# A new order of work for each engine in a hybrid sparse attention layer

### Which function is being tuned?

```
h = rms_norm(x, norm_g);  proj = h @ w_in
q_a, c_kv, q_idx, k_idx, w_idx, z_a, q_b, k_cmp, v_cmp, k_slc, v_slc, k_win, v_win, g_b, z_b = split(proj)
kv_a = rms_norm(c_kv) @ w_kv_up
score = sum_h w_idx[h] * relu(q_idx[h] @ k_idx.T * 64**-0.5), causal
sel   = top_k(score, 256)
o_a = softmax(q_a @ k_a[sel] * 64**-0.5 + t5_bias) @ v_a[sel]
o_b = g0 * softmax(compressed) + g1 * softmax(selected) + g2 * softmax(window of 512)
out = x + concat(o_a * silu(z_a), o_b * silu(z_b)) @ w_out
```

### What was edited?

The words of all three lists get a new order; nothing else in the file differs. The counts of filler matmuls, of projection pieces, of search steps and of attention jobs are the same. What goes to another engine is the following.

- Upper halves: QB0, QB1 from ScalarE to VectorE; KC from VectorE to ScalarE; O3 from GpSimd to VectorE.
- Remainders: QB1 from VectorE to GpSimd; O3 from GpSimd to VectorE.
- Copies of transposed x by VectorE (second half of a tile): tile 7 before; tiles 0, 2, 5 and 8 after.
- Copies of transposed probabilities by VectorE: blocks 4, 14, 16, 18, 19, 23, 24, 25, 26, 30 before; 4, 15, 20, 21, 24, 25, 29 after.
- Scalings by VectorE: jobs 0, 2, 3, 6, 9, 10, 14, 15, 17, 19, 20, 24, 25, 30, 31 before; 0, 2, 3, 6, 9, 10, 15, 16, 20, 21, 23, 27, 28, 29, 30 after. By ScalarE: 26 and 29 before; 24 after. Jobs 14 and 15 have 768 columns, 18 and 19 have 512, 22 and 23 have 256; 24 and 25 have 1,024, 26 and 27 768, 28 and 29 512, 30 and 31 256; 16, 17, 20 and 21 have 63.

The diff, cut to the start, the end of the projections and the end of attention, and the loads:

```diff
 ORDER = """
-scale.0 root.0 warm.4 scale.1 spread warm.8 sq.0 sq.1 warm.12 x.0 warm.4 scale.2 warm.4 warm.8 sq.2 x.1 high.act.SM
-root.1 low.dve.SM.0 warm.4 low.dve.SM.1 root.2 warm.12 x.2 root.3 root.4 sq.3 root.5 rt.sm.0 sq.4 rt.sm.1 sm.0 sq.5
-scale.3 scale.4 sm.1 x.3 scale.5 high.act.QI0 gains sq.6 low.dve.QI0.0 sm.2 low.dve.QI0.1 x.4 root.6 root.7 norm.sm.0
...
-low.pool.Z2.0 bit.7 rt.kw.2 drop.7 low.pool.Z2.1 trial.7 rt.kw.3 bit.6 high.act.Z3 drop.6 low.pool.Z2.2 norm.kw.0 kw.2
-trial.6 bit.5 drop.5 trial.5 bit.4 norm.kw.1 drop.4 norm.kw.2 kw.3 kw.4 tr.ks.3 trial.4 bit.3 tr.kw.0 drop.3
-low.pool.Z2.3 trial.3 norm.kw.3 kw.5 bit.2 drop.2 tr.up.3 kw.6 low.pool.Z3.0 rt.kw.4 rt.kw.5 trial.2 norm.kw.4 tr.kw.1
-bit.1 norm.kw.5 low.pool.Z3.1 drop.1 kw.7 rt.kw.6 trial.1 tr.qa.0 rt.kw.7 norm.kw.6 norm.kw.7 low.pool.Z3.2 z.2 bit.0
-drop.0 trial.0 tr.kw.3 tr.qa.1 low.pool.Z3.3 tr.kw.2 select.0 z.3 tr.z.0 tr.z.1
+warm.4 warm.12 warm.4 gains spread scale.0 root.0 sq.0 root.1 sq.1 warm.4 warm.8 root.2 scale.1 root.3 sq.2 xv.0
+warm.12 high.act.SM scale.2 low.dve.SM.0 warm.4 rt.sm.0 warm.8 low.dve.SM.1 sq.3 x.1 scale.3 xv.2 root.4 sq.4 sm.0
+norm.sm.0 scale.4 sq.5 sm.1 x.3 root.5 high.act.QI0 scale.5 sm.2 low.dve.QI0.0 low.dve.QI0.1 rt.sm.1 x.4 sq.6 root.6
...
+trial.7 bit.6 drop.6 trial.6 bit.5 norm.kw.1 kw.3 drop.5 rt.kw.3 trial.5 bit.4 drop.4 trial.4 bit.3 rt.kw.4
+low.pool.Z2.2 tr.up.3 rt.kw.5 norm.kw.2 kw.4 drop.3 high.act.Z3 tr.ks.3 trial.3 norm.kw.3 bit.2 kw.5 drop.2
+low.pool.Z2.3 trial.2 tr.qa.0 kw.6 norm.kw.4 norm.kw.5 tr.kw.0 low.pool.Z3.0 bit.1 drop.1 kw.7 tr.kw.1 rt.kw.6
+norm.kw.6 trial.1 bit.0 drop.0 trial.0 norm.kw.7 tr.qa.1 tr.z.0 z.2 rt.kw.7 tr.kw.2 low.pool.Z3.1 tr.kw.3 z.3 select.0
+low.pool.Z3.2 low.pool.Z3.3 tr.z.1
 LOADS = """
-x.0 eye small x.1 x.2 c.SM x.3 x.4 x.5 c.QI0 x.6 x.7 c.QI1 causal cmp_small x.8 c.KC c.QB0 c.KS cmp_weights c.QB1
+eye x.0 small x.1 x.2 c.SM x.3 x.4 x.5 c.QI0 x.7 x.6 x.8 c.QI1 c.KC c.QB0 causal c.KS cmp_small cmp_weights c.QB1
 c.QA0 c.QA1 c.Z0 c.Z1 c.KW c.Z2 c.Z3
 """
...
 ATTENTION = """
-qk.0 qk.1 qk.2 dscale.0 pscale.1 qk.3 qk.4 dscale.2 high.dve.O0 low.pool.O0.0 low.pool.O0.1 low.pool.O0.2 qk.5
...
-qk.28 low.pool.O3.1 tv.24 low.pool.O3.2 qk.29 tv.25 pscale.28 tv.26 pv.22 pv.23 y.1 pv.24 pv.25 ylow.1 pv.26 t.27 t.28
-ascale.29 qk.30 qk.31 dscale.30 t.29 outb.0 outb.1 tv.30 pv.27 pv.28 pv.29 t.31 dscale.31 y.0 t.32 pv.30 ylow.0 pv.31
-pv.32 low.pool.O3.3
+qk.0 qk.1 dscale.0 qk.2 qk.3 pscale.1 qk.4 dscale.2 high.dve.O0 qk.5 t.0 low.pool.O0.0 pscale.4 qk.6 dscale.3 t.1 qk.7
...
+low.pool.O2.3 y.1 pv.23 pv.24 pv.25 t.27 dscale.28 qk.30 ylow.1 high.dve.O3 t.28 qk.31 low.dve.O3.0 pscale.31 pv.26
+tv.29 low.dve.O3.1 outb.0 dscale.29 outb.1 t.30 pv.27 t.31 t.32 dscale.30 pv.28 pv.29 y.0 pv.30 ylow.0 pv.31 pv.32
```

More of the change, by code:

```diff
@@ L168 @@
 ORDER = """
-scale.0 root.0 warm.4 scale.1 spread warm.8 sq.0 sq.1 warm.12 x.0 warm.4 scale.2 warm.4 warm.8 sq.2 x.1 high.act.SM
-root.1 low.dve.SM.0 warm.4 low.dve.SM.1 root.2 warm.12 x.2 root.3 root.4 sq.3 root.5 rt.sm.0 sq.4 rt.sm.1 sm.0 sq.5
-scale.3 scale.4 sm.1 x.3 scale.5 high.act.QI0 gains sq.6 low.dve.QI0.0 sm.2 low.dve.QI0.1 x.4 root.6 root.7 norm.sm.0
-x.5 sq.7 scale.6 scale.7 norm.sm.1 rt.sm.2 qi.0 high.dve.QI1 sm.3 x.6 low.dve.QI1.0 norm.sm.2 norm.sm.3 sm.4 sq.8
-low.dve.QI1.1 scale.8 xv.7 sm.5 tr.sm.1 rt.sm.3 high.dve.KC norm.sm.4 root.8 rt.sm.4 qi.1 norm.sm.5 x.8 tr.qi.0
@@ L174 @@
[L174 to L188, removed]
@@ new lines @@
+warm.12 high.act.SM scale.2 low.dve.SM.0 warm.4 rt.sm.0 warm.8 low.dve.SM.1 sq.3 x.1 scale.3 xv.2 root.4 sq.4 sm.0
+norm.sm.0 scale.4 sq.5 sm.1 x.3 root.5 high.act.QI0 scale.5 sm.2 low.dve.QI0.0 low.dve.QI0.1 rt.sm.1 x.4 sq.6 root.6
+root.7 scale.6 xv.5 qi.0 norm.sm.1 sq.7 sm.3 x.6 high.dve.QI1 norm.sm.2 tr.sm.1 low.dve.QI1.0 scale.7 sq.8 sm.4
+low.dve.QI1.1 norm.sm.3 tr.qi.0 sm.5 norm.sm.4 rt.sm.2 high.act.KC scale.8 x.7 qi.1 norm.sm.5 tr.sm.3 rt.sm.3 xv.8
+rt.sm.4 tr.sm.2 sm.6 tr.sm.5 sigmoid tr.sm.0 root.8 tr.sm.4 norm.sm.6 rt.sm.5 sm.7 tr.qi.1 kc.0 norm.sm.7 tr.sm.6
@@ new lines @@
+tr.sm.7 rest.kc.0 low.pool.KC.0 high.dve.KS score.0 low.pool.KC.1 score.1 low.pool.KC.2 score.2 score.3 kc.1
+low.dve.KS.0 score.4 low.dve.KS.1 score.5 score.6 score.7 out.kc.0 search bit.30 out.kc.1 drop.30 trial.30
+high.dve.QB0 bit.29 low.pool.KC.3 kc.2 low.dve.QB0.0 rt.sm.6 drop.29 trial.29 out.kc.2 out.kc.3 low.dve.QB0.1 kc.3
+ks.0 rt.sm.7 bit.28 drop.28 trial.28 bit.27 up.0 high.dve.QB1 drop.27 norm.ks.0 trial.27 bit.26 drop.26 norm.up.0
+trial.26 qb.0 bit.25 rt.up.0 drop.25 trial.25 bit.24 drop.24 pos trial.24 ks.1 bit.23 cmp up.1 up.2 high.act.QA0
@@ new lines @@
+drop.23 low.dve.QA0.0 norm.ks.1 low.pool.QB1.0 trial.23 low.pool.QB1.1 low.pool.QB1.2 bit.22 qb.1 norm.up.1 add
+drop.22 ks.2 low.pool.QB1.3 low.dve.QA0.1 trial.22 bit.21 norm.ks.2 drop.21 trial.21 rt.up.1 qa.0 bit.20 rows.qb.0
+drop.20 trial.20 bit.19 gate.0 drop.19 high.dve.QA1 trial.19 low.dve.QA1.0 rt.up.2 norm.up.2 bit.18 cmpout drop.18
+up.3 tr.ks.0 low.dve.QA1.1 trial.18 rt.up.3 high.dve.Z0 ks.3 up.4 rt.up.4 bit.17 low.pool.Z0.0 low.pool.Z0.1
+low.pool.Z0.2 tr.up.0 drop.17 norm.ks.3 norm.up.3 trial.17 ks.4 low.pool.Z0.3 qa.1 norm.ks.4 bit.16 drop.16 trial.16
@@ new lines @@
+norm.up.4 rt.up.5 bit.15 drop.15 tr.qb.0 tr.up.1 trial.15 bit.14 drop.14 tr.ks.1 ks.5 up.5 low.dve.Z1.0 low.dve.Z1.1
+trial.14 rows.qb.1 norm.ks.5 norm.up.5 high.act.Z1 bit.13 z.0 tr.kc.0 ks.6 tr.ks.2 drop.13 tr.up.2 up.6 rt.up.6
+trial.13 low.dve.KW.0 high.act.KW rt.up.7 low.dve.KW.1 rt.kw.0 norm.ks.6 rows.qa.0 bit.12 norm.up.6 drop.12 trial.12
+bit.11 rt.kw.1 z.1 rt.kw.2 drop.11 trial.11 ks.7 up.7 bit.10 drop.10 norm.ks.7 kw.0 norm.up.7 trial.10 bit.9 tr.qb.1
+drop.9 trial.9 kw.1 norm.kw.0 bit.8 drop.8 trial.8 high.act.Z2 kw.2 rows.qa.1 bit.7 drop.7 low.pool.Z2.0 low.pool.Z2.1
@@ L201 @@
 ATTENTION = """
-qk.0 qk.1 qk.2 dscale.0 pscale.1 qk.3 qk.4 dscale.2 high.dve.O0 low.pool.O0.0 low.pool.O0.1 low.pool.O0.2 qk.5
[L203 to L209, removed]
-qk.28 low.pool.O3.1 tv.24 low.pool.O3.2 qk.29 tv.25 pscale.28 tv.26 pv.22 pv.23 y.1 pv.24 pv.25 ylow.1 pv.26 t.27 t.28
-ascale.29 qk.30 qk.31 dscale.30 t.29 outb.0 outb.1 tv.30 pv.27 pv.28 pv.29 t.31 dscale.31 y.0 t.32 pv.30 ylow.0 pv.31
-pv.32 low.pool.O3.3
+qk.0 qk.1 dscale.0 qk.2 qk.3 pscale.1 qk.4 dscale.2 high.dve.O0 qk.5 t.0 low.pool.O0.0 pscale.4 qk.6 dscale.3 t.1 qk.7
+t.2 pv.0 select.1 low.pool.O0.1 t.3 low.pool.O0.2 pv.1 pv.2 high.act.O1 low.pool.O0.3 pscale.5 pscale.7 tv.4 qk.8 qk.9
+dscale.6 pv.3 t.5 t.6 select.2 qk.10 low.pool.O1.0 pv.4 low.pool.O1.1 t.7 t.8 select.3 qk.11 pv.5 pscale.8 pv.6 pv.7
+t.9 dscale.9 qk.12 pscale.11 select.4 low.pool.O1.2 qk.13 t.10 qk.14 dscale.10 pv.8 pv.9 low.pool.O1.3 pscale.12 t.11
+pscale.13 qk.15 select.5 t.12 qk.16 qk.17 pscale.14 pv.10 pv.11 low.pool.O2.0 t.13 dscale.15 qk.18 qk.19 t.14 qk.20
+dscale.16 pv.12 pv.13 pscale.17 qk.21 tv.15 pv.14 t.16 pscale.19 t.17 pscale.18 qk.22 pv.15 pv.16 dscale.21 select.6
+pv.17 t.18 t.19 pscale.22 low.pool.O2.1 qk.23 dscale.20 low.pool.O2.2 qk.24 qk.25 tv.20 ascale.24 qk.26 dscale.23
+tv.21 pscale.25 qk.27 pscale.26 pv.18 pv.19 pv.20 pv.21 t.22 t.23 qk.28 tv.24 tv.25 dscale.27 qk.29 t.26 pv.22
+low.pool.O2.3 y.1 pv.23 pv.24 pv.25 t.27 dscale.28 qk.30 ylow.1 high.dve.O3 t.28 qk.31 low.dve.O3.0 pscale.31 pv.26
+tv.29 low.dve.O3.1 outb.0 dscale.29 outb.1 t.30 pv.27 t.31 t.32 dscale.30 pv.28 pv.29 y.0 pv.30 ylow.0 pv.31 pv.32
 """
```

### Where does the old version spend its time?

The page is one execution under the profiler, slowest core; times in us unless marked ns, Lnnn a source line. Parts: engine busy times, 40 slices in busy tenths (PEclk is TensorE's granted clock), DMA queues, the critical chain, the costliest instruction groups (busy, mean ns, idle before and its releaser), DMA issues.

```text
span 245.2 us, 5079 instructions; the slowest of 8 cores (243.6 to 245.2 us)
## 1 busy us (share of the span) xinstructions
PE 234.2 (96%) x1827; PEld 207.5 (85%) x1827; DVE 195.1 (80%) x391; ACT 153.0 (62%) x474; POOL 113.8 (46%) x150
## 2 busy tenths in 40 slices
PE   8999999999999999999999999999689899999985
PEld 3699999998778899999999999998466787669985
DVE  0368988833858999899999999999999999988332
ACT  3478966655838346975479865867768776486110
POOL 0314975680000001256673289785079846689400
PEclk9999999999999999999999999999889999999999
DMA  6999824136000474164055550499930001700002
GB/s 151 286 326 352 278 53 128 51 124 171 4 0 8 163 205 142 27 163 155 11 166 174 162 180 10 105 220 224 332 118 3 1 1 27 232 3 1 4 0 86
DMA packets 16555, 29.70 MB, mean 121 GB/s; under 512 B 1169, under 2 KB 13329, under 8 KB 15506
## 3 DMA queue, kind: packets, MB, share of 16 engines
q1 hardware_dynamic: 16528, 29.38, 41.8%
q10 hardware_dynamic: 2, 0.00, 0.0%
HBM read 28.86 MB, written 0.52 MB: 120 GB/s over the span
## 4 chain that ended last, share of the span: by engine, by line
PE 53%; DVE 29%; ACT 9%; issue 5%; POOL 2%; DVEq 0%; POOLq 0%; ACTq 0%
PE ps L1321 14%; DVE selmask L1082 11%; PE ps L1317 9%; PE ps L1495 5%; PE ps L1507 5%; DVE w_low L1032 5%; PE ps L1405 3%; PE ps L1445 3%; PE ps L1480 3%; PE ps L1365 2%; PE ps L1280 2%; ACT w_high L802 2%; DVE topk_state L1107 2%; DVE kw L1063 2%; PE ps L1452 2%
## 5 line engine op out<-in xcount | busy, mean ns | idle before, releaser
L1321 PE MATMUL ps<-w_high,ht_parts 128*128 128x256 f32 (+1 forms) x384 | 50.2, 283 | 0.0
L1321 PEld LDWEIGHTS ps<-w_high,ht_parts 128*128 128x128 f32 x384 | 46.8, 191 | 0.2
L1082 DVE TENSOR_SCALAR_CACHE_REDUCE selmask<-score,topk_state 128x1024 bf16<-128x1024 f32 x33 | 44.0, 1335 | 1.0
L724 POOL TENSOR_TENSOR w_low<-w_raw,w_high 128x512 fp32r<-128x512 f32 x28 | 37.4, 1334 | 7.8 <-DVE w_high L1025 6.1
L693 POOL TENSOR_SCALAR ssq<-ssq 128x1 f32<-128x1 f32 (+2 forms) x24 | 7.5, 313 | 61.9 <-ACT va L823 52.3
L1321 PE MATMUL ps<-w_low,ht_parts 128*128 128x256 f32 (+1 forms) x192 | 26.6, 281 | 0.3 <-DVE w_low L1032 0.2
L789 ACT ACTIVATE junk<-ps 128x64 bf16<-128x64 f32 (+2 forms) x74 | 17.1, 255 | 15.5 <-PE ps L1321 15.4
L1032 DVE TENSOR_TENSOR w_low<-w_raw,w_high 128x1024 fp32r<-128x1024 f32 (+1 forms) x20 | 23.7, 1215 | 1.4 <-ACT w_high L802 1.4
L1321 PEld LDWEIGHTS ps<-w_low,ht_parts 128*128 128x128 f32 x192 | 24.3, 192 | 0.6 <-DVE w_low L1032 0.6
L862 ACT ACTIVATE nat<-ps,ssq 128x64 f32<-128x64 f32 x48 | 12.1, 331 | 15.8 <-POOL ssq L694 12.4
L1321 PE MATMUL ps<-w_high,hq_parts 128*128 128x256 f32 (+1 forms) x160 | 21.9, 289 | 0.0
(11 more groups left out here) (198 smaller groups left out, 533.6 us busy)
## 6 DMA issues: line engine op xcount, KB each, us to landing
w_raw<-in_w_chunks SPq DMA_DIRECT2D x16, 1024.0 KB, 7.4
x_in<-in_x SPq DMA_DIRECT2D x8, 512.0 KB, 11.7
attention<-in_lines SPq DMA_DIRECT2D x8, 256.0 KB, 7.3
w<-in_w_cmp SPq DMA_DIRECT2D x1, 1024.0 KB, 5.6
wo_raw<-in_w_chunks SPq DMA_DIRECT2D x1, 1024.0 KB, 7.3
w_raw<-in_w_narrow SPq DMA_DIRECT2D x1, 896.0 KB, 10.4
attention<-in_lines SPq DMA_DIRECT2D x4, 192.0 KB, 7.0
x_in<-in_xq SPq DMA_DIRECT2D x1, 512.0 KB, 11.4
```

The lines of the kernel that those rows point to most:

```text
L724: nc.gpsimd.tensor_tensor(lo.bitcast(F32R), raw, hi, ALU.subtract).then_inc(s_wlo_pool, 1)
L1082: then(nc.vector.tensor_scalar(selmask[:, :], score, at, start, op, ALU.add, accum_out=into))
L1321: last = mm(bank[:, 0:w.shape[1]], h.bitcast(F32R), w, start=begin, stop=end)
```

### How fast was the old version?

| | |
|---|---|
| time before, median of 3 runs | 247.56 us (247.52 to 247.66) |
| the profiled execution: its own time / its span | 246.97 / 245.2 us |
| spans of the eight cores | 243.6 to 245.2 us |
| busy: TensorE / VectorE / ScalarE / GpSimd | 234.2 / 195.1 / 153.0 / 113.8 us |
| granted TensorE clock of the cores | 0.986 to 1.000 |

### What was predicted before the run?

TensorE was taken to bound the kernel up to 160 us, VectorE from there to 220 us. Of 5.5 us TensorE misses there, about a quarter returns: 247.6 - 1.3 = 246.3 us, range 244.6 to 248.3 us.

### What happened to the run time?

Change in run time: -0.7%.

| | median | runs | against the kernel before |
|---|---|---|---|
| before | 247.54 us | 247.22 to 247.71, 6 runs | |
| after | 245.84 us | 245.51 to 245.97, 5 runs | 0.993 (0.9916 to 0.9943) |

The new order saves 1.7 us of 247.5 us.

A forecast was written before the change was run, and what follows sets the result against it.

The forecast's parts named there:

- the number and form of TensorE's instructions stay, so only idle time moves: Whole kernel: TensorE's instructions, filler matmuls included, keep number and form, so the change can only move idle time.
- TensorE stands still for 0.02 us of 140 to 160 us, so up to 160 us there is nothing to gain: Ahead of attention: TensorE, idle 0.02 us of 140 to 160 us, itself bounds the kernel up to 160 us.
- ahead of attention the moves between VectorE and GpSimd about cancel: Ahead of attention: VectorE takes QB0's and QB1's upper halves for KC's, gives QB1's remainders to GpSimd; about cancels.
- VectorE has 4.2 us less up to 220 us, and 1.3 us come back in attention: Attention: three copies (2.1 us) and six scaling pieces (2.1 us) fewer shorten VectorE's chain by 4.2 us; 1.3 us return.
- The "quarter": Attention, 160 to 220 us: of 5.5 us that TensorE misses, about a quarter, 1.3 us, returns; much is latency.
- the end stays as it is: After attention: the last products and four stores stay unchanged.
- 3.6 predicted: Late attention: VectorE makes O3 itself, 1.2 + 2.4 = 3.6 us, only after the last large jobs.
- the way to the other side: Z3's GpSimd remainders: z.3 waits 1.5 us, O3 delays as much, 1 us regained: 249.6 us; slower 0.25.

### Why was the prediction right in the time and wrong in the place?

**The main cause.** The new order takes TensorE's small waits out of the projections. From the first weight product to the first logits a core took 152.0 us before and 150.7 us after. TensorE loads the weights of each matmul ahead of it, and a late engine shows as a wait of that load. Here is every weight load in that stretch on core 1 of the kernel before that had to wait for over 0.15 us; the wait stands in brackets, with the engine that ended it.

```profile
...
19.89 0.97 PEld L1321 LDWEIGHTS ps<-w_low,ht_parts 128*128 128x128 f32 x8 [0.40 <-DVE w_low L1032]
...
61.18 0.76 PEld L1365 LDWEIGHTS ps<-ki,qi_parts 128*128 128x128 f32 x4 [0.63 <-ACT relu L913]
62.10 0.77 PEld L1365 LDWEIGHTS ps<-ki,qi_parts 128*128 128x128 f32 x4 [0.17 <-ACT relu L913]
...
70.75 0.76 PEld L1365 LDWEIGHTS ps<-ki,qi_parts 128*128 128x128 f32 x4 [0.63 <-ACT relu L913]
71.67 0.77 PEld L1365 LDWEIGHTS ps<-ki,qi_parts 128*128 128x128 f32 x4 [0.16 <-ACT relu L913]
...
107.36 0.53 PEld L1399 LDWEIGHTS ps<-cmp_buffers 64*63 64x63 f32 x8 [0.33 <-issue]
...
115.61 1.97 PEld L1321 LDWEIGHTS ps<-w_high,hq_parts 128*128 128x128 f32 x16 [0.21 <-ACT nat L862]
...
122.81 0.30 PEld L1294 LDWEIGHTS ps<-small_sb,ckvT 128*128 128x128 f32 x2 [0.54 <-ACT nat L862]
...
130.05 0.14 PEld L1344 LDWEIGHTS ps<-eye,kc_nat 64*128 64x128 f32 x1 [0.17 <-issue]
...
139.11 1.01 PEld L1321 LDWEIGHTS ps<-w_low,ht_parts 128*128 128x128 f32 x8 [0.23 <-DVE w_low L1032]
...
164.76 0.20 PEld L1355 LDWEIGHTS ps<-eye,nat 128*128 128x128 f32 x2 [0.33 <-issue]
...
169.26 0.42 PEld L1355 LDWEIGHTS ps<-eye,z_qdup 128*128 128x128 f32 x4 [0.34 <-DVE kw L1063]
...
```

And the same on core 1 of the kernel after:

```profile
...
62.33 0.76 PEld L1365 LDWEIGHTS ps<-ki,qi_parts 128*128 128x128 f32 x4 [0.63 <-ACT relu L913]
63.26 0.77 PEld L1365 LDWEIGHTS ps<-ki,qi_parts 128*128 128x128 f32 x4 [0.17 <-ACT relu L913]
...
71.91 0.76 PEld L1365 LDWEIGHTS ps<-ki,qi_parts 128*128 128x128 f32 x4 [0.63 <-ACT relu L913]
72.83 0.77 PEld L1365 LDWEIGHTS ps<-ki,qi_parts 128*128 128x128 f32 x4 [0.16 <-ACT relu L913]
...
109.75 0.30 PEld L1294 LDWEIGHTS ps<-small_sb,ckvT 128*128 128x128 f32 x2 [0.52 <-ACT nat L862]
...
169.64 0.42 PEld L1355 LDWEIGHTS ps<-eye,z_qdup 128*128 128x128 f32 x4 [0.74 <-DVE kw L1063]
...
```

The four waits of the scores (0.63, 0.17, 0.63, 0.16 us) are in both. The others sum to 2.55 us before (0.40 + 0.33 + 0.21 + 0.54 + 0.17 + 0.23 + 0.33 + 0.34) and to 1.26 us after (0.52 + 0.74). The difference is 1.29 us, and so is that of the stretch on this core (152.02 and 150.73 us). The largest one gone is the first: 0.40 us until VectorE had made the remainders of the narrow weights, which now stand ahead of the second tile's remainders in its order. Another 0.55 us came where VectorE follows TensorE into attention: from the first logits to the first biased logits 2.46 us before, 1.91 us after. There VectorE works without a wait in both kernels. Its last pieces of the window keys, core 1 before and then after:

```profile
...
169.78 0.98 DVE L1063 SCALAR_TENSOR_TENSOR kw<-ps,small_sb,kw 64x256 fp32r<-64x256 f32 x2
...
```

```profile
...
168.58 1.99 DVE L1063 SCALAR_TENSOR_TENSOR kw<-ps,small_sb,kw 64x256 fp32r<-64x256 f32 x4
...
```

Before, two of them began after TensorE had begun the first logits (169.65 us); after, all four were begun ahead of it (170.03 us). TensorE waits 0.4 us longer for them and VectorE reaches the first logits sooner.

Together that is 1.8 us ahead of attention. In attention six of the eight cores give 0.4 us back, so from the first product to the end such a core is 1.4 us shorter. Ahead of the first product the new order adds a wait of TensorE for VectorE of 0.24 us. Measured were 1.7 us (1.4 to 2.1 us by the interval). Two more kernels with the same stretches ahead of attention, the one with a VectorE piece put back behind the first search pass and the one with ScalarE's copies put back between the scores, took 0.9944 and 0.9942 of the time of before, 1.4 us less. The remaining 0.3 us up to 1.7 us no trace here places. With the order ahead of attention new and the attention list old, the kernel took 0.9957 of the time of before; with the attention list alone new, 0.9989. No run took away these waits of TensorE alone, one by one.

**Step: the number and form of TensorE's instructions stay, so only idle time moves.** Right, and it is what holds the sum together: the loads of that stretch are busy for 142.1 us before and 142.0 us after.

**Step: TensorE stands still for 0.02 us of 140 to 160 us, so up to 160 us there is nothing to gain.** This step failed, twice over. It took 20 us for the whole: of the eight waits that were 2.55 us together one at most falls between 140 and 160 us, and the others lie at 20 us, from 107 to 139 us, and behind 160 us. And it read the matmul row, whose ends are modelled and overlap. From the first product to the first logits that row shows 1.3 us of idle before and 1.4 us after, so it does not show the gain at all, where the loads' row shows waits of 4.1 and 2.9 us. The Trainium skill, page "Perfetto Trace Analysis", section "Identifying the Most-Contended Engine", holds matmul busy time for no good measure of how close a kernel is to its limit, because matmuls are pipelined, and looks at the busy share of the weight loads among others. The trace agrees: in this stretch of 152.0 us before the matmuls have 150.8 us, the loads 142.1 us.

**Step: ahead of attention the moves between VectorE and GpSimd about cancel.** Their sum does: from the first product to the first logits VectorE is busy for 129.7 us before and 130.6 us after, GpSimd for 70.0 and 69.6 us. That sum did not decide. Putting one piece of 1.2 us on VectorE back behind the first search pass changed nothing (152.64 us against 152.69 us to the first biased logits, 245.78 us in all); moving that piece ahead in the kernel before changed 0.2 us. What decided was the place of a piece in its engine's order. With the casts of the chunks QB0 and QB1 on ScalarE and QB1's remainders on VectorE, at the same places in the order, the kernel took 257.24 us: TensorE stood 7.95 us for VectorE's remainders, and within that wait its clock fell to half for 10 to 14 us. With these words further ahead it still took 250.32 us: on the slowest core ScalarE stood 3.2 us for a transfer with other work behind it, TensorE then stood 2.7 us and had half the clock for 3.41 us.

**Step: VectorE has 4.2 us less up to 220 us, and 1.3 us come back in attention.** (The "quarter" is one of the 5.5 us that TensorE misses; of 4.2 us it is nearly a third.) This term was too large. The relief is there: 3.6 us less of VectorE's time on cores with the full clock. What came back is 0.77 us where the clock is full (51.86 to 51.09 us, with the attention list alone new), and in the kernel after on six of eight cores nothing: there the stretch took 52.3 us, 0.4 us more than before. On five of the six it went with the time at which TensorE had the half clock. Windows of core 1 after, from the first biased logits to the output product (the last three columns are the granted clock, the DMA share and GB/s):

```profile
...
171.93:176.45 4.52, 2.46 (x13) 1.74 (x12) 4.32 (x12) 3.67 (x10) 0.40 (x1) 1.00 1.07 313
176.45:179.86 3.41, 2.96 (x13) 2.50 (x12) 3.04 (x9) 1.43 (x3) 2.08 (x2) 0.50 0.76 255
179.86:224.22 44.36, 42.10 (x382) 31.87 (x380) 39.71 (x111) 32.98 (x77) 29.44 (x29) 1.00 0.14 37
...
```

And of core 3:

```profile
...
171.05:174.57 3.52, 1.84 (x10) 1.19 (x8) 3.32 (x7) 2.76 (x6) 0.00 (x0) 1.00 1.05 326
174.57:177.98 3.41, 3.03 (x10) 2.55 (x11) 3.34 (x12) 1.95 (x8) 1.55 (x2) 0.50 0.97 326
177.98:222.17 44.19, 42.62 (x386) 32.36 (x384) 39.48 (x114) 33.33 (x77) 30.46 (x30) 1.00 0.11 39
...
```

Both had half the clock for 3.41 us. On core 3 it began 3.5 us after the first biased logits and the stretch took 51.12 us; on core 1 it began 4.5 us after them, and the stretch took 52.29 us. When the half clock ends, core 1 is 7.93 us behind its first biased logits and core 3 6.93 us, and what is left takes both as long (44.36 and 44.19 us, with 382 and 386 matmuls): the later one has bought nothing for its extra microsecond. The sixth core had half the clock for 6.83 us, from 3.2 us on, and took 52.3 us too. The old attention list did not lose this. In the kernel before four cores had 3.41 us of half clock that began 4.6 to 4.7 us after the first biased logits and took 51.9 us, as did the core that had none. The time is that of the slowest core, so the six decide, the more so as the five with the late half clock are those that began their first product last (18.8 to 19.3 us). That the position of this stretch makes the 1.2 us is read from these traces (in all kernels with the new attention list, all cores with 3.41 us of half clock that began 2.1 to 3.9 us after the biased logits took 51.1 to 51.3 us, all that began 4.0 to 4.6 us after them 52.3 us); no run set it on purpose.

**Step: the end stays as it is.** Right: 19.79 and 19.85 us from the output product to the end. The last weight chunk of the output projection, O3, took 3.7 us on VectorE (3.6 predicted), was done 0.3 us ahead of TensorE's need, and held nothing up.

**Step: the way to the other side, 1.5 us of wait in the last projection (z.3) for GpSimd's remainders.** It did not come. The last wait of TensorE ahead of attention is the one for VectorE's pieces of the window keys, 0.74 us after and 0.34 us before.

So 246.3 us was forecast and 245.84 us measured, with 1.8 us of gain ahead of attention where none was seen, and between 0.8 us of gain and 0.4 us of loss in attention where 1.3 us was forecast. That the sum was nearly right is luck: the two errors nearly cancel.

### What carries over to other kernels?

Where TensorE looks fully busy, read the waits of its weight loads before calling the stretch bound: eight waits of 0.2 to 0.5 us were 2.5 us here, and half of it could be had by order alone. A piece of work that moves between engines is to be costed by its place in the new engine's queue, and by what stands behind it while it waits for a transfer, not by its length: with the casts and remainders of two chunks (QB) on other engines the kernel took 4.5 us or 11.4 us more than the kernel after, by their places, and part of that was the half clock that came with TensorE's wait. Where one semaphore counts the pieces of many chunks, a wait for one chunk can take in a piece of another: 2.6 us of a wait of 7.95 us came from that. And a list that was planned as a whole is not cut in two: the front of the new order in front of the old rest was 3% slower than the kernel before.

### What was not expected of the hardware?

The moment at which TensorE's pace doubles at the start differs by core and run. The filler matmuls (128 x 256, bf16) come every 0.21 us at first and then every 0.11 us, from 9.4 us on core 0 and from 12.2 us on core 4 of the kernel before. The same 32 of them took 4.7 us on the one and 6.0 us on the other, and so the first weight product began anywhere between 17.5 and 18.9 us. The profile's clock column shows 1.00 there all the same. By the Trainium skill, "TensorE: Matmul & The Clock Gate", section "Part 1: The HAM clock gate", the chip judges TensorE's activity in a rhythm of its own that does not start with the kernel, which is why the point of change varies. The trace agrees that it varies, by 2.8 us between these two cores of one run.

Half the clock for 3.41 us came after stretches in which TensorE was not idle but only thin: 2.46 us busy of 4.52 us on core 1 after, with no single wait over 1.1 us in the matmul row. What 3.41 us of it cost in attention depended on the order of work and the moment: at most 0.2 us with the old list, at most 0.2 us or 1.2 us with the new one. In the kernel with the casts and remainders of two chunks (QB) moved back, where it began within TensorE's idle stretch of 7.95 us, it lasted 10 to 14 us.
